# Two decoder blocks in one launch: who forms the low part of the split weights, and where the convolution's partial sums lie

## The chip, the cores and the metric

The kernel runs on one core of one Trainium2 chip. The metric is the device time of one launch in microseconds (us). Before the change three runs gave a median of 2038.83 us (2037.73 to 2039.31). The engines are called PE (matmul), PEld (its weight load), ACT (ScalarE), DVE (VectorE), POOL (GpSimd) and SP (which here only issues DMAs).

## The reference, cut to what matters

Fifteen phases follow each other on one activation matrix of 256 tokens by 1024 channels. Four are plain gated FFNs, two are FFNs with a short convolution over tokens, four are mixers (HGRN, latent attention, stick-breaking attention with pooling, gated linear attention), the rest are norms, gates and small projections. The two FFN forms are these:

```python
def _swiglu(h, w_in, w_out):
    gate, up = jnp.split(h @ w_in, 2, axis=-1)
    return (jax.nn.silu(gate) * up) @ w_out
# conv FFN: (gate, up) = split(h @ w_up); each of their channels goes through
#   y[t] = w0*u[t-2] + w1*u[t-1] + w2*u[t] + b
# and then silu(gate) * up @ w_down
```

The FFN hidden width is 2816, worked off in 11 groups of 256.

## The kernel before, in words

Everything is float32. A product keeps the accuracy of float32 by splitting both operands in a high part, rounded to the matmul's format, and a low part, which is the rest: `hi` = round(w), `lo` = w - hi. Each 128x128 weight tile then takes three matmuls (L328: a_hi with w_hi, L329: a_lo with w_hi, L330: a_hi with w_lo), each over 256 tokens.

**The weight stream.** All weights come as one sequence of units of up to 16 tiles (128 x 2048 floats, 1 MB). Three slots take them in turn; each slot has `raw`, `w_hi` and `w_lo`. For each unit:

- SP issues the DMA into `raw` (L2105) once the rest of the unit three places earlier has been formed, which is the last reader of that slot's `raw`.
- ACT rounds it to `w_hi` (L282, `round_unit`) once PE has used the unit three places earlier (`unit_used`) and the DMA has landed.
- The rest `w_lo` = raw - w_hi is formed by DVE (L302, `dve_rest`, one instruction over the unit) for the units of the loops of the six FFN phases, 180 of them, and by POOL (L2146, pieces of `REST_COLS` = 512 columns) for all other units: first and last units of the FFNs and all units of the other phases.
- PE waits for it (`use_tiles`, L317) on one of three semaphores `lo_ready0` to `lo_ready2`, one for each slot.

**An FFN phase** (`pe_ffn`, `act_ffn`, `dve_ffn`). `.first` brings the up and gate projection of group 0. Then ten iterations of `.loop`, three units each: unit 0 is the gate half of the next group (into PSUM bank 0 of `wk`), unit 1 its up half (bank 1), unit 2 the down projection of the present group (into `acc`, four banks). `.last` is the down projection of group 10. For each group DVE moves the two halves out of PSUM times the norm's factor (L684, L692), ACT takes silu (L637), DVE multiplies (L725, `h_val`), ACT rounds (L645, L647, `h_hi`), DVE takes the rest (L728, `h_lo`). Each engine's instructions stand in a fixed order written out by hand. DVE's rests of the next iteration's units stand inside this chain: unit 0's between L684 and L692, those of units 1 and 2 ahead of L725 or behind L728. ACT's order for one iteration is: round unit 0, round unit 1, silu, `h_hi`, round unit 2.

**The convolution** (L629 on ACT, L705 and L714 on DVE). For each half and each of its two channel tiles ACT forms w2*u[t]+b (`cv[0]`, `cv[1]`), DVE adds w1*u[t-1] (into `cv[2]`, `cv[3]`) and w0*u[t-2] (into `cv[4]`, `cv[5]`). All six lie in SBUF in `work`. L725 multiplies silu(`cv[4]`) with `cv[5]`.

**In the first phase, ffn0**, the rotary angles are computed: DVE (`dve_angles`, L1299 to L1309, 18 instructions on 256 columns, each waiting for the one ahead) directly behind group 0, and ACT the two sines (L1315) ahead of its rounding of unit 0 of the loop's second iteration.

Of the kernel before, what the change touches and what calls it, by code (L numbers as in the profile page):

```python
# [19 lines left out]
F32 = mybir.dt.float32  # L20
# [159 lines left out]
def build(nc, weights, xT, pT, positions, params, pool_w, w_a2, consts, level_mask, out, phases=PHASES):  # L180
# [14 lines left out]
    with ExitStack() as ctx:  # L195
# [99 lines left out]
        rests_on_dve = [ph[1] + ".loop" for ph in phases if ph[0] in ("ffn", "conv")]  # L295

        def dve_rest(v, seg, i, k):

            slot = stream_at(seg, i, k)[0]
            n = seg.T * P  # L300
            v.wait_ge(S("hi_ready"), seg.unit(i, k) + 1)
            nc.vector.tensor_tensor(w_lo[slot][:, 0:n], raw[slot][:, 0:n], w_hi[slot][:, 0:n].bitcast(F32),  # L302
                                    ALU.subtract).then_inc(S(f"lo_ready{slot}"), 1)

# [4 lines left out]
        def use_tiles(pe, seg, i, first, handlers, signal=None, at_tile=None):  # L309


            n_real = len(seg.tiles(0))
            for t, handler in enumerate(handlers, first):
                k, at = divmod(t, seg.T)
                slot, turn = stream_at(seg, i, k)
                if at == 0:
                    pe.wait_ge(S(f"lo_ready{slot}"), turn + 1)  # L317
                cols = slice(at * P, at * P + P)
                last = handler(w_hi[slot][:, cols], w_lo[slot][:, cols])
                if at == seg.T - 1 or t == n_real - 1:  # L320
                    last.then_inc(S("unit_used"), 1)
                elif t == at_tile:
                    last.then_inc(S(signal), 1)
# [288 lines left out]
        cv = [work[:, 1544 + 512 * q:2056 + 512 * q].rearrange("p (n t) -> p n t", n=2) for q in range(6)]  # L612

        def act_ffn(act, name, conv):
# [4 lines left out]
            def group(j):  # L619

                if conv:
                    for half in range(2):
                        act.wait_ge(S("up_read"), 2 * (n0 + j) + 1 + half)
                        src = (ff_gate, ff_up)[half]
                        need(act, "conv_one", 4 * (c0 + j) - 4 + 2 * half + 2)
                        for n in range(2):
                            tile = j * 2 + (22 * half + n)
                            col = (tile + 44 * conv_index[name]) * 4
                            nc.scalar.activation(cv[half][:, n, :], src[:, n, 2:258], ACT.Identity, scale=param("conv", col + 2),  # L629
                                                 bias=param("conv", col + 3)).then_inc(S("conv_last"), 1)  # L630
                    act.wait_ge(S("conv_two"), 4 * (c0 + j) + 2)
                    need(act, "h_ready", n0 + j)
                    nc.scalar.activation(ff_act, cv[4], ACT.Silu).then_inc(S("silu"), 1)
                else:
                    act.wait_ge(S("up_read"), 2 * (n0 + j) + 1)
                    need(act, "h_ready", n0 + j)
                    nc.scalar.activation(ff_act, ff_gate[:, :, 0:SEQ], ACT.Silu).then_inc(S("silu"), 1)  # L637

            def hidden(j, used, half_used=0):
                act.wait_ge(S("h_ready"), n0 + j + 1)  # L640
                if type(j) is int and j == 0:
                    need(act, "unit_used", used)
                else:
                    act.wait_ge(S("half_out_used"), half_used)
                nc.scalar.activation(h_hi[:, 0, :], h_val[:, 0, :], ACT.Copy).then_inc(S("h_hi_ready"), 1)  # L645
                need(act, "unit_used", used)
                nc.scalar.activation(h_hi[:, 1, :], h_val[:, 1, :], ACT.Copy).then_inc(S("h_hi_ready"), 1)  # L647
# [22 lines left out]
        def dve_ffn(v, name, conv):  # L670
# [5 lines left out]
            def group(seg, i, j, ahead=()):  # L676
# [8 lines left out]
                if 0 in ahead:  # L685
                    dve_rest(v, loop, j, 0)
# [6 lines left out]
                if not conv:  # L693
                    for k in (1, 2):
                        if k in ahead[:-1]:
                            dve_rest(v, loop, j, k)
                if conv:
                    for half in range(2):
                        src = (ff_gate, ff_up)[half]
                        for n in range(2):  # L700
                            col = (j * 2 + (22 * half + n) + 44 * conv_index[name]) * 4
                            v.wait_ge(S("conv_last"), 4 * (c0 + j) + 2 * half + n + 1)
                            v.wait_ge(S("up_read"), 2 * (n0 + j) + 1 + half)
                            need(v, "conv_two", 4 * (c0 + j) - 4 + 2 * half + n + 1)
                            nc.vector.scalar_tensor_tensor(cv[2 + half][:, n, :], src[:, n, 1:257], param("conv", col + 1),  # L705
                                                           cv[half][:, n, :], ALU.mult, ALU.add).then_inc(S("conv_one"), 1)
                        if half == 0:
                            need(v, "silu", n0 + j)
                        else:
                            need(v, "h_ready", n0 + j)  # L710
                        for n in range(2):
                            col = (j * 2 + (22 * half + n) + 44 * conv_index[name]) * 4
                            v.wait_ge(S("conv_one"), 4 * (c0 + j) + 2 * half + n + 1)
                            nc.vector.scalar_tensor_tensor(cv[4 + half][:, n, :], src[:, n, 0:256], param("conv", col),  # L714
                                                           cv[2 + half][:, n, :], ALU.mult, ALU.add).then_inc(S("conv_two"), 1)
                    for k in (1, 2):
                        if k in ahead[:-1]:
                            dve_rest(v, loop, j, k)
# [6 lines left out]
                nc.vector.tensor_tensor(h_val[:, :, :], ff_act, cv[5] if conv else ff_up[:, :, 0:SEQ], ALU.mult).then_inc(S("h_ready"), 1)  # L725
                for k in range(2):
                    v.wait_ge(S("h_hi_ready"), 2 * (n0 + j) + (k + 1))
                    nc.vector.tensor_tensor(h_lo[:, k, :], h_val[:, k, :], h_hi[:, k, :].bitcast(F32), ALU.subtract).then_inc(S("h_lo_ready"), 1)  # L728
                if 2 in ahead[-1:]:
                    dve_rest(v, loop, j, 2)  # L730

            dve_rest(v, loop, 0, 0)
# [6 lines left out]
            group(first, 0, 0, ahead=(1, 2, None))  # L739
            if name == angles_in:  # L740
                dve_angles(v)
            with v.Fori(0, NJ - 2) as j:
                group(loop, j, j + 1, ahead=(0, 1, 2))
            group(loop, NJ - 2, NJ - 1)
# [1350 lines left out]
        def _(sp):  # L2095

            tables_behind = segs[angles_in + ".loop"] if angles_in else next(iter(segs.values()))
            for s in segs.values():
                w = weights[s.name]

                def load(i, k, row, turn):

                    slot = stream_at(s, i, k)[0]
                    need(sp, f"lo_ready{slot}", turn)
                    sp.dma_start(raw[slot][:, 0:s.T * P], w[row]).then_inc(S(f"raw_landed{slot}"), 16)  # L2105
                straight = s.n if s.n == 1 else int(s.base < SLOTS)
                for i in range(straight):
                    for k in range(s.per):
                        load(i, k, i * s.per + k, stream_at(s, i, k)[1])
# [4 lines left out]
                if s.n > straight:  # L2114
                    with sp.Fori(straight, s.n) as i:
                        rows = [sp.snap(i * s.per + k) for k in range(s.per)]
                        turns = [sp.snap(i * (s.per // SLOTS) + (s.base + k) // SLOTS) for k in range(s.per)]
                        for k in range(s.per):
                            load(i, k, rows[k], turns[k])
# [14 lines left out]
        def _(g):  # L2134
            nc.gpsimd.memset(zero[:, :].bitcast(F32), 0.0).then_inc(S("zero_ready"), 1)
            nc.gpsimd.memset(eps[:, :], EPS).then_inc(S("eps_ready"), 1)
            for s in segs.values():
                if s.name in rests_on_dve:
                    continue

                def rest(i, k):
# [6 lines left out]
                    last.then_inc(S(f"lo_ready{slot}"), 1)  # L2148
# [189 lines left out]
```

## Time and profile before

| | us |
|---|---|
| median of three runs | 2038.83 |
| the profiled execution, whole | 2033.37 |
| its span in the trace | 2031.5 |
| PE busy in it | 1886.8 |
| POOL busy in it | 538.0 |

The profiled execution is one run, 5.5 us (0.27%) below the median of the three. "Busy" of PE counts matmuls, which overlap each other. A row of the timeline tells when an instruction or a merged stretch of the same instructions began, how long it took, and in brackets how long its engine had idled ahead of it and what released it.

### The profile page before, as it was taken

The page shows a single profiled execution, that of the slowest core. Times are in us where ns is not written, and L with a number is a line of the kernel's source. Part 1 is how long each engine was busy: PE and PEld are TensorE (multiplying, and loading weights), DVE is VectorE, ACT ScalarE, POOL GpSimd, SP SyncE. Part 2 cuts the span into 40 slices and gives each one's busy share as a digit, 9 for nine tenths or more (in the row PEclk, how much of TensorE's full clock was granted, in tenths as well). Part 3 has the DMA queues.
Part 4 walks back from the last instruction along what each step waited for, and adds up shares of the span by engine and source line. Part 5 has one row for each costly group of instructions (what it writes and reads, how often), then busy time and mean ns, then how long its engine had stood idle before and what let it go on. Part 6 is the DMA issues. An engine that isn't in the chain of part 4 may idle for free.

```text
span 2031.5 us, 37971 instructions
## 1 busy us (share of the span) xinstructions
PE 1886.8 (93%) x14978; PEld 1839.2 (91%) x14978; DVE 1182.1 (58%) x1708; ACT 971.8 (48%) x1108; POOL 538.0 (26%) x427
## 2 busy tenths in 40 slices
PE   7999799889998799989998999879789999989999
PEld 7999789879998799987897999878789999989999
DVE  6654778755553555544555555463367774337776
ACT  5443667653444743352334444453355555545554
POOL 2002546610005300054552000564310016570001
PEclk9999999989998899998999999889899998999999
DMA  6556323335543455532333555242225452343553
GB/s 224 198 186 223 111 103 108 119 108 184 185 163 98 149 203 180 183 119 78 124 117 111 191 186 174 88 157 83 104 107 186 184 195 97 110 166 130 183 180 116
DMA packets 47025, 300.05 MB, mean 148 GB/s; under 512 B 5216, under 2 KB 5600, under 8 KB 18800
## 3 DMA queue, kind: packets, MB, share of 16 engines
q1 hardware_dynamic: 46960, 299.15, 41.6%
q8 instruction: 44, 0.72, 0.1%
q14 instruction: 21, 0.17, 0.0%
HBM read 298.08 MB, written 1.05 MB: 147 GB/s over the span
## 4 chain that ended last, share of the span: by engine, by line
PE 67%; issue 16%; POOL 7%; DVE 7%; ACT 3%; DMA 1%; POOLq 0%; SPq 0%; ACTq 0%; DVEq 0%
PE wk L328 12%; PE wk L330 12%; PE wk L329 12%; POOL w_lo L2146 7%; PE acc L328 6%; PE acc L330 6%; PE acc L329 6%; PE wk L339 2%; PE wk L340 2%; PE wk L338 2%; DVE x_lo L516 1%; ACT w_hi L282 1%; DVE sumsq L530 1%; PE wk L1383 1%; PE wk L1381 1%
## 5 line engine op out<-in xcount | busy, mean ns | idle before, releaser
L2146 POOL TENSOR_TENSOR w_lo<-raw,w_hi 128x512 fp32r<-128x512 f32 (+2 forms) x421 | 537.2, 1308 | 1478.7 <-ACT w_hi L282 1478.7
L328 PE MATMUL wk<-x_hi,w_hi 128*128 128x256 f32 x2688 | 777.0, 289 | 45.1 <-DVE x_lo L516 22.7
L282 ACT ACTIVATE w_hi<-raw 128x2048 fp32r<-128x2048 f32 (+6 forms) x313 | 538.0, 1726 | 524.0 <-PE wk L330 393.3
L329 PE MATMUL wk<-x_lo,w_hi 128*128 128x256 f32 x2688 | 768.6, 286 | 0.0
L330 PE MATMUL wk<-x_hi,w_lo 128*128 128x256 f32 x2688 | 768.5, 286 | 0.0
L328 PEld LDWEIGHTS wk<-x_hi,w_hi 128*128 128x128 f32 x2688 | 524.5, 195 | 51.9 <-DVE x_lo L516 24.5
L329 PEld LDWEIGHTS wk<-x_lo,w_hi 128*128 128x128 f32 x2688 | 524.3, 195 | 0.4
L330 PEld LDWEIGHTS wk<-x_hi,w_lo 128*128 128x128 f32 x2688 | 523.6, 195 | 0.0
L302 DVE TENSOR_TENSOR w_lo<-raw,w_hi 128x2048 fp32r<-128x2048 f32 x180 | 411.8, 2290 | 160.3 <-ACT w_hi L282 160.3
L328 PE MATMUL acc<-h_hi,w_hi 128*128 128x256 f32 x1376 | 393.1, 286 | 27.3 <-DVE h_lo L1084 10.3
L329 PE MATMUL acc<-h_lo,w_hi 128*128 128x256 f32 x1376 | 388.5, 282 | 0.0
L330 PE MATMUL acc<-h_hi,w_lo 128*128 128x256 f32 x1376 | 388.1, 282 | 0.0
L328 PEld LDWEIGHTS acc<-h_hi,w_hi 128*128 128x128 f32 x1376 | 263.5, 191 | 30.2 <-DVE h_lo L1084 11.6
L330 PEld LDWEIGHTS acc<-h_hi,w_lo 128*128 128x128 f32 x1376 | 263.3, 191 | 0.0
L329 PEld LDWEIGHTS acc<-h_lo,w_hi 128*128 128x128 f32 x1376 | 262.7, 191 | 0.2
L645 ACT ACTIVATE h_hi<-h_val 128x256 fp32r<-128x256 f32 x66 | 27.6, 417 | 187.1 <-DVE h_val L725 187.1
L338 PE MATMUL wk<-w_hi,x_hi 128*128 128x128 f32 x384 | 106.3, 277 | 0.0
L339 PE MATMUL wk<-w_lo,x_hi 128*128 128x128 f32 x384 | 105.6, 275 | 0.0
L340 PE MATMUL wk<-w_hi,x_lo 128*128 128x128 f32 x384 | 105.5, 275 | 0.0
L692 DVE TENSOR_TENSOR work<-wk,rstd 128x512 f32<-128x512 f32 x66 | 45.6, 691 | 88.9 <-PE wk L330 88.9
L728 DVE TENSOR_TENSOR h_lo<-h_val,h_hi 128x256 fp32r<-128x256 f32 x132 | 55.3, 436 | 51.9 <-ACT h_hi L645 35.6
L684 DVE TENSOR_TENSOR work<-wk,rstd 128x512 f32<-128x512 f32 x66 | 45.5, 689 | 55.5 <-PE wk L330 45.4
(285 smaller groups left out, 2028.3 us busy)
## 6 DMA issues: line engine op xcount, KB each, us to landing
raw<-w_ffn_loop SPq DMA_DIRECT2D x120, 1024.0 KB, 4.8
raw<-w_conv_loop SPq DMA_DIRECT2D x60, 1024.0 KB, 4.8
raw<-w_hgrn_loop SPq DMA_DIRECT2D x18, 896.0 KB, 4.5
raw<-w_mla_loop SPq DMA_DIRECT2D x18, 768.0 KB, 4.2
raw<-w_ple SPq DMA_DIRECT2D x24, 448.0 KB, 3.2
raw<-w_odd_loop SPq DMA_DIRECT2D x12, 704.0 KB, 4.0
raw<-w_ffn_first SPq DMA_DIRECT2D x6, 1024.0 KB, 4.8
raw<-w_even_loop SPq DMA_DIRECT2D x6, 1024.0 KB, 4.7
```

The source lines that it names most:

```text
L282: nc.scalar.activation(w_hi[slot][:, 0:seg.T * P], raw[slot][:, 0:seg.T * P], ACT.Copy).then_inc(S("hi_ready"), 1)
L302: nc.vector.tensor_tensor(w_lo[slot][:, 0:n], raw[slot][:, 0:n], w_hi[slot][:, 0:n].bitcast(F32), ALU.subtract).then_inc(S(f"lo_ready{slot ...
L328: nc.tensor.matmul(dst, hi, a_hi, start=start, stop=False, skip_group_check=True)
L329: nc.tensor.matmul(dst, hi, a_lo, start=False, stop=False, skip_group_check=True)
L330: return nc.tensor.matmul(dst, lo, a_hi, start=False, stop=stop, skip_group_check=True)
L338: nc.tensor.matmul(dst_of(b), a_hi[:, tok], hi, start=start and b == 0, stop=False, skip_group_check=True)
L339: nc.tensor.matmul(dst_of(b), a_hi[:, tok], lo, start=False, stop=False, skip_group_check=True)
L340: last = nc.tensor.matmul(dst_of(b), a_lo[:, tok], hi, start=False, stop=True, skip_group_check=True)
L684: nc.vector.tensor_tensor(ff_gate[:, :, o:o + SEQ], bank[0], over_tokens(rstd[:, :], 2), ALU.mult).then_inc(S("up_read"), 1)
L692: nc.vector.tensor_tensor(ff_up[:, :, o:o + SEQ], bank[1], over_tokens(rstd[:, :], 2), ALU.mult).then_inc(S("up_read"), 1)
L728: nc.vector.tensor_tensor(h_lo[:, k, :], h_val[:, k, :], h_hi[:, k, :].bitcast(F32), ALU.subtract).then_inc(S("h_lo_ready"), 1)
L2146: last = nc.gpsimd.tensor_tensor(w_lo[slot][:, a:b], raw[slot][:, a:b], w_hi[slot][:, a:b].bitcast(F32), ALU.subtract)
```

## The change

All rests are formed by POOL, in pieces of 512 columns; `dve_rest` and its calls go. One semaphore `lo_ready`, counted over all units, takes the place of the three. The convolution's partial sums lie in the two free PSUM banks of `wk` (2 and 3), and each step writes over its operand: `cv` has two members for six. In the convolution phases the product of silu and up is written to `cv[0]` in place of `h_val`, and both `h_lo` steps wait for both `h_hi` steps.

```diff
-        def dve_rest(v, seg, i, k):
-            slot = stream_at(seg, i, k)[0]
-            n = seg.T * P
-            v.wait_ge(S("hi_ready"), seg.unit(i, k) + 1)
-            nc.vector.tensor_tensor(w_lo[slot][:, 0:n], raw[slot][:, 0:n], w_hi[slot][:, 0:n].bitcast(F32),
-                                    ALU.subtract).then_inc(S(f"lo_ready{slot}"), 1)
...
-                    pe.wait_ge(S(f"lo_ready{slot}"), turn + 1)
+                    pe.wait_ge(S("lo_ready"), seg.unit(i, k) + 1)
...
-        cv = [work[:, 1544 + 512 * q:2056 + 512 * q].rearrange("p (n t) -> p n t", n=2) for q in range(6)]
+        cv = [wk[:, 2 + half, :].rearrange("p (n t) -> p n t", n=2) for half in range(2)]
...
-                        need(act, "conv_one", 4 * (c0 + j) - 4 + 2 * half + 2)
+                        need(act, "h_lo_ready" if half == 0 else "h_ready", (2 if half == 0 else 1) * (n0 + j))
...
-                    nc.scalar.activation(ff_act, cv[4], ACT.Silu).then_inc(S("silu"), 1)
+                    nc.scalar.activation(ff_act, cv[0], ACT.Silu).then_inc(S("silu"), 1)
...
-                nc.scalar.activation(h_hi[:, 0, :], h_val[:, 0, :], ACT.Copy).then_inc(S("h_hi_ready"), 1)
+                nc.scalar.activation(h_hi[:, 0, :], h_src[:, 0, :], ACT.Copy).then_inc(S("h_hi_ready"), 1)
...
-                if 0 in ahead:
-                    dve_rest(v, loop, j, 0)
...
-                            v.wait_ge(S("conv_last"), 4 * (c0 + j) + 2 * half + n + 1)
+                            v.wait_ge(S("conv_last"), 4 * (c0 + j) + 2 * half + 2)
...
-                            nc.vector.scalar_tensor_tensor(cv[4 + half][:, n, :], src[:, n, 0:256], param("conv", col),
-                                                           cv[2 + half][:, n, :], ALU.mult, ALU.add).then_inc(S("conv_two"), 1)
+                            nc.vector.scalar_tensor_tensor(cv[half][:, n, :], src[:, n, 0:256], param("conv", col),
+                                                           cv[half][:, n, :], ALU.mult, ALU.add).then_inc(S("conv_two"), 1)
...
-                nc.vector.tensor_tensor(h_val[:, :, :], ff_act, cv[5] if conv else ff_up[:, :, 0:SEQ], ALU.mult).then_inc(S("h_ready"), 1)
+                h_dst = cv[0] if conv else h_val
+                nc.vector.tensor_tensor(h_dst[:, :, :], ff_act, cv[1] if conv else ff_up[:, :, 0:SEQ], ALU.mult).then_inc(S("h_ready"), 1)
...
-                    v.wait_ge(S("h_hi_ready"), 2 * (n0 + j) + (k + 1))
+                    v.wait_ge(S("h_hi_ready"), 2 * (n0 + j) + (2 if conv else k + 1))
...
-            dve_rest(v, loop, 0, 0)
             v.wait_ge(S("rstd_ready"), 2 * norm_index[name] + 2)
...
-                    need(sp, f"lo_ready{slot}", turn)
+                    need(sp, "lo_ready", free_at)
...
-                if s.name in rests_on_dve:
-                    continue
...
-                    last.then_inc(S(f"lo_ready{slot}"), 1)
+                    last.then_inc(S("lo_ready"), 1)
```

## Rows read from the trace of the kernel before

**Rows 1.** The page: the span, and busy time, share and instructions of engines.
```profile
span 2031.5 us, 37971 instructions
...
PE 1886.8 (93%) x14978; PEld 1839.2 (91%) x14978; DVE 1182.1 (58%) x1708; ACT 971.8 (48%) x1108; POOL 538.0 (26%) x427
```
**Rows 2.** The page: the chain that ended last, share of the span by engine.
```profile
PE 67%; issue 16%; POOL 7%; DVE 7%; ACT 3%; DMA 1%; POOLq 0%; SPq 0%; ACTq 0%; DVEq 0%
```
**Rows 3.** Stretches: us; PE, PEld, DVE, ACT, POOL busy (instructions); clock, DMA, GB/s.
```profile
1425.00:1429.00 4.00, 4.00 (x36) 4.00 (x35) 2.23 (x4) 2.19 (x3) 4.00 (x4) 1.00 0.36 147
62.50:79.60 17.10, 17.10 (x145) 17.10 (x145) 9.65 (x8) 6.99 (x6) 0.00 (x0) 1.00 0.52 183
425.90:431.20 5.30, 5.27 (x24) 5.27 (x25) 3.00 (x6) 2.01 (x5) 0.00 (x0) 0.50 0.50 190
1677.20:1680.70 3.50, 3.50 (x19) 3.50 (x18) 0.00 (x0) 0.64 (x1) 2.78 (x3) 0.51 0.02 5
```
**Rows 4.** Timeline of PE, whole kernel: matmuls behind an idle stretch.
```profile
45.28 0.39 PE L328 MATMUL wk<-x_hi,w_hi 128*128 128x256 f32 x1 [1.01 <-DVE w_lo L302]
...
425.93 0.58 PE L328 MATMUL acc<-h_hi,w_hi 128*128 128x256 f32 x1 [7.38 <-DVE h_lo L1084]
...
1091.72 0.38 PE L328 MATMUL acc<-h_hi,w_hi 128*128 128x256 f32 x1 [2.65 <-DVE h_lo L1520]
...
1506.94 0.35 PE L328 MATMUL wk<-x_hi,w_hi 128*128 128x256 f32 x1 [1.56 <-DVE w_lo L302]
...
1676.24 0.39 PE L328 MATMUL acc<-h_hi,w_hi 128*128 128x256 f32 x1 [3.05 <-DVE h_lo L728]
...
2021.94 0.39 PE L328 MATMUL acc<-h_hi,w_hi 128*128 128x256 f32 x1 [0.69 <-DVE h_lo L728]
```
**Rows 5.** DVE's rests as a group of instructions, and POOL's timeline at 1690 us.
```profile
L302 DVE TENSOR_TENSOR w_lo<-raw,w_hi 128x2048 fp32r<-128x2048 f32 x180 | 411.8, 2290 | 160.3 <-ACT w_hi L282 160.3
...
1690.05 14.95 POOL L2146 TENSOR_TENSOR w_lo<-raw,w_hi 128x512 fp32r<-128x512 f32 x12 [7.11 <-ACT w_hi L282]
```
**Rows 6.** Timeline of ACT in one iteration of ffn0's loop: rounding of units.
```profile
68.52 1.91 ACT L282 ACTIVATE w_hi<-raw 128x2048 fp32r<-128x2048 f32 x1 [3.54 <-PE wk L330]
74.28 1.92 ACT L282 ACTIVATE w_hi<-raw 128x2048 fp32r<-128x2048 f32 x1 [3.85 <-PE wk L330]
...
85.70 1.91 ACT L282 ACTIVATE w_hi<-raw 128x2048 fp32r<-128x2048 f32 x1 [3.54 <-PE wk L330]
```
**Rows 7.** Timeline: DVE with POOL idle (first), and DVE and POOL together.
```profile
10.68 0.48 DVE L516 SCALAR_TENSOR_TENSOR x_lo<-x,par,x_hi 128x256 fp32r<-128x256 f32 x1
...
246.78 1.30 DVE L1024 TENSOR_SCALAR work<-work,small 128x256 f32<-128x256 f32 x1
...
1337.58 1.49 DVE L516 SCALAR_TENSOR_TENSOR x_lo<-x,small,x_hi 128x256 fp32r<-128x256 f32 x1
...
1338.75 1.46 POOL L2146 TENSOR_TENSOR w_lo<-raw,w_hi 128x512 fp32r<-128x512 f32 x1
```
**Rows 8.** Timeline of ACT and DVE in the opening of ffn0.
```profile
25.74 3.70 ACT L282 ACTIVATE w_hi<-raw 128x2048 fp32r<-128x2048 f32 x2
...
30.75 0.64 ACT L637 ACTIVATE work<-work 128x512 f32<-128x512 f32 x1
...
34.64 0.29 DVE L1302 TENSOR_SCALAR tmp<-tmp 128x256 f32<-128x256 f32 x1
...
40.68 0.42 ACT L1315 ACTIVATE cos<-cos 128x256 f32<-128x256 f32 x1 [2.61 <-DVE cos L1309]
41.00 3.70 ACT L282 ACTIVATE w_hi<-raw 128x2048 fp32r<-128x2048 f32 x2
```
**Rows 9.** Timeline in conv0: ACT's opening, DVE's last group; then L684's group.
```profile
1490.58 3.69 ACT L282 ACTIVATE w_hi<-raw 128x2048 fp32r<-128x2048 f32 x2
...
1670.67 1.51 DVE L705 SCALAR_TENSOR_TENSOR work<-work,par 128x256 f32<-128x256 f32 x1
...
L684 DVE TENSOR_TENSOR work<-wk,rstd 128x512 f32<-128x512 f32 x66 | 45.5, 689 | 55.5 <-PE wk L330 45.4
```

## What the change will do to the time

> **What bounds the kernel.** I read the page first: PE is busy 93% of the span, POOL 26% [rows 1], and the chain that ended last lies 67% on PE [rows 2]; the 16% "issue" in it is time in which PE's next matmul waits for nothing. Then the stretches. In a loop of an FFN phase PE has no idle time at all: 145 matmuls in 17.10 us, 0.118 us each, at clock 1.00 (2.4 GHz) [rows 3]. The reader is to see that nothing taken from DVE can shorten these loops, which are 60 iterations of 144 matmuls. So I went through PE's timeline for its idle stretches and kept those that this change touches [rows 4]: 1.01 us in ffn0 (waiting for a rest by DVE), 1.56 us in the opening of conv0 (the same; a second of 1.56 stands at 1854.99 in conv1), 3.05 us at the end of conv0 and 0.69 us at the end of conv1 (both waiting for `h_lo`). All other idle time of PE lies in mixers, gates and norms, where POOL made the rests already.
>
> **Rests move from DVE to POOL.** 180 units, 2.29 us each on DVE, 411.8 us in all [rows 5]. On POOL twelve pieces of 512 took 14.95 us, 1.245 each, so a unit takes 4.98 us [rows 5] and POOL gets 180 x 4.98 = 897 us more. Is it hidden? In the loop ACT begins to round unit 0 at 68.52 and again 17.18 us later, unit 1 at 74.28 [rows 6]; it starts when PE has just finished with that slot. PE comes back to the slot after the two other units, 2 x 5.7 = 11.4 us later. Rounding takes 1.9 and the rest 5.0, which leaves 4.5 us; the rest by DVE left 7.2. POOL's own load is 3 x 4.98 = 14.9 of 17.18 us, and the starts are 5.8 apart, so no queue builds up. SP's load into `raw` waits for the rest, so it comes 2.7 us later; it is issued some 10 us before ACT wants it, against a landing of 4.8. Cost in the loops: 0.
>
> **Does POOL disturb others?** With POOL at work in a whole stretch PE made 36 matmuls in 4.00 us, clock 1.00 [rows 3], so PE isn't slowed (0 to 0). DVE is: an x_lo of 256 columns took 0.48 us with POOL idle and 1.49 beside it, eight in a row, while each of POOL's pieces went from 1.245 to 1.46 [rows 7]. A tensor_scalar took 1.30 for 0.29 [rows 7, 8]. One DVE instruction of this kind thus costs up to 1.0 us, and a piece of POOL's 0.2. In an FFN iteration L725 and the two L728 are of this kind (two operands in SBUF). They cost POOL 3 x 0.2 and end some 3 us later at most, but the 2.29 us of the rest ahead of L725 are gone, and PE wants `h_lo` only at the end of the up half. Hidden.
>
> The Trainium skill speaks against the change in "GPSIMD Engine Reference", 4.1 Engine selection: elementwise work on a tile belongs on VectorE, GpSimd being about twice as slow; its table in 3.1 has 4497 ns against 2293 for 2048 columns. The rows have 4.98 against 2.29. By the page's figure a unit would have 5.0 us to spare where the row leaves 4.5, and the sum stays as it is; its advice would decide the matter only if the rests were on PE's path, which is the second rival below.
>
> **ffn0's opening.** Here the cover is missing. ACT rounds unit 0 of the second iteration (u7) only behind the sine of the angles (40.68), at 41.00 [rows 8], and PE started on it at 45.28, after 1.01 us of idling [rows 4]. What is late next? Three terms. (a) The angles: silu ends at 31.39 [rows 8], L725 could start 0.7 us earlier than it did. But POOL has two rests to form from 27.7, both units' rounding starting at 25.74 [rows 8]: 8 pieces, busy until 38. L725, two L728 and the first two of the angles' 18 instructions fall into this; each waits for a piece, 1.0 us each, 5 in all. Rounding of u7 then starts at 41.00 - 0.7 + 5.0 = 45.3 and ends at 47.2. (b) The rest: 4.98 plus 2 or 3 disturbed pieces (0.5) on POOL, so it ends at 52.7. PE starts 52.7 - 45.28 = 7.4 us later. (c) The clock: PE has then idled 8.4 us. Behind 7.38 us of idling the first matmul took 0.58 [rows 4] and the next 5.30 us had clock 0.50 (1.2 GHz) with 24 matmuls, which at 0.118 take 2.8: 2.5 us lost [rows 3]. Behind 2.65 us of idling the matmul took 0.38 [rows 4]. Sum +9.9. Bounds: without any collision 40.3 + 1.9 + 5.0 = 47.2 and no fall of the clock, +1.9; with two more waiting instructions +12.
>
> The Trainium skill has a rule on this in "SBUF — State Buffer", Who interferes with whom: of GpSimd and a VectorE instruction with two SBUF inputs the one that comes first has the shared ports for its whole instruction and the other fully blocks. Taken by itself it would let a wait be as long as a whole piece, 1.25 us for each of the five, and (a) would be 6.2. The row of x_lo shows 1.0, and the sum uses that.
>
> **The convolution phases.** (d) Openings: ACT had rounded units 0 and 1 by 1494.3 [rows 9], while DVE got to unit 1's rest behind the eight convolution steps, and PE waited 1.56 us. POOL forms unit 0's rest from 1492.5 to 1497.5 and unit 1's to 1502.5, and PE wants it at 1505.4. Gone: 2 x 1.56 = -3.1. (e) End of conv0: two L705 took 1.5 each beside POOL (one at 1670.67 is shown [rows 9]). With `cv` in PSUM one operand alone is in SBUF; the instruction of that sort that I have a row for, L684 (512 columns from PSUM), has 0.689 as the mean of 66 [rows 9], so few or none of them waited. That saves 2.0, less 0.3 since `h_lo` now waits for both `h_hi`, less 0.4 since L705 waits for both L629 of its half: -1.3. The idle time falls from 3.05 to 1.75, so PE should keep its clock; the fall behind the 3.05 cost 3.50 us for 19 matmuls [rows 3], 1.3 above 19 x 0.118. Together -2.6; bounds 0 and -4.3. (f) End of conv1: at most the 0.69; I take -0.5. No row shows ACT or DVE writing to PSUM in place; its nearest rows are reads from PSUM at the same speed, so 0, and in the loops it is hidden by 5 us anyway.
>
> **Sum:** +9.9 - 3.1 - 2.6 - 0.5 = +3.7 us on the profiled 2031.5 (2033.37 whole), 0.18%. Carried over to the median: 2038.83 + 3.7 = 2042.5 us.
>
> **The rivals.**
> Second: POOL becomes the bound of the loops. Place: each of 60 iterations. It decides once POOL's twelve pieces take more than 17.18 us, that is 1.43 each; if every piece were disturbed as in the x_lo stretch (1.46), they would take 17.5, +0.35 x 40 in the plain FFNs, whose DVE chain has the two-operand instructions: +14 on top, 2056 us. Against it: three such instructions for twelve pieces. The skill's advice above is this case.
> Third: ffn0's stall comes and the convolution pays nothing back, since PSUM as destination or the added waits cost what the contention did: +9.9 - 3.1 + 0 = +6.8, to +9.9 if unit 1's rest is late on POOL too. 2046 to 2049. For it: no row for PSUM as destination. Against: the openings' idle time was a wait for a rest and nothing else.
> Fourth, the faster end: the angles slip between POOL's pieces, +1.9 in ffn0, and the convolution pays all: 1.9 - 3.1 - 4.3 - 0.7 = -6; 2033 us. Against: the row of eight x_lo, of which none slipped through.
> That the change does nothing of what it says I leave out: the instructions plainly change engine.
>
> **Chances.** The forecast 0.64, own range -1 to +7; second 0.08; third 0.17; fourth 0.11. About 0.2% (4 us) is what a measurement can tell from no change. The forecast's own sum lies just inside: of its 0.64 I count 0.40 as within and 0.24 as slower. Slower: 0.24 + 0.08 + 0.15 = 0.47. Faster: 0.07 of the fourth. Same: the rest, 0.46. The range leaves out the second rival and the tail of the fourth: 2035 to 2049.
>
> **What would show it.** In the new trace: POOL busy about 1435 us; PE without idle time in the loops; a wait of PE of some 8 us near 52 on POOL's w_lo with clock 0.50 behind it; no waits at conv openings; less than 2 us at the end of conv0 and no fall of the clock there; L516, L725, L728 beside POOL at 1.0 to 1.5. Wrong it is if PE waits for POOL inside loops, or if the wait near 45 has stayed short.

## The result, and the profile after the change

| | before | after |
|---|---|---|
| median, us (11 runs each) | 2038.09 (2036.31 to 2039.74) | 2044.18 (2039.12 to 2047.53) |
| profiled execution, whole, us | 2033.37 | 2044.90 |
| its span, us | 2031.5 | 2043.1 |
| POOL busy in it, us | 538.0 | 1476.9 |
| granted clock, mean | 0.964 | 0.958 |

The ratio is 1.0025 (95% interval 1.0016 to 1.0034): +5.1 us, 3.3 to 6.9, slower by a little more than this kernel's measurement can tell from nothing; the medians alone differ by 6.1. The forecast was +3.7.

The page of the kernel after, its lines that answer to [rows 1, 2] and to L302's in [rows 5]:

```profile
span 2043.1 us, 38773 instructions
...
PE 1893.1 (93%) x14978; PEld 1844.2 (90%) x14978; DVE 838.7 (41%) x1528; ACT 970.7 (48%) x1108; POOL 1476.9 (72%) x1147
...
PE 67%; POOL 15%; issue 9%; DVE 5%; ACT 2%; DMA 1%; POOLq 0%; SPq 0%; DVEq 0%; ACTq 0%
...
L2117 POOL TENSOR_TENSOR w_lo<-raw,w_hi 128x512 fp32r<-128x512 f32 (+2 forms) x1141 | 1476.2, 1327 | 552.5 <-ACT w_hi L282 549.7
```

939 us of work went to POOL, the span grew by 11.6 us, and PE's share of the chain stayed at 67% (POOL's rose from 7% to 15%): nearly all of it is hidden. The places where it isn't are again found in PE's timeline, behind idle stretches (line numbers are some ten lower now: L318 is the old L328, L706 the old L728). They answer to 45.28, 1676.24 and 2021.94 of [rows 4]:

```profile
53.03 0.58 PE L318 MATMUL wk<-x_hi,w_hi 128*128 128x256 f32 x1 [8.18 <-POOL w_lo L2117]
...
1690.14 0.38 PE L318 MATMUL acc<-h_hi,w_hi 128*128 128x256 f32 x1 [2.08 <-DVE h_lo L706]
...
2033.55 0.39 PE L318 MATMUL acc<-h_hi,w_hi 128*128 128x256 f32 x1 [0.93 <-DVE h_lo L706]
```

The waits of 1.56 us in the openings of conv0 and conv1 have no counterpart. How the 8.18 us arise is told by DVE, ACT and POOL in ffn0's opening (timelines of the kernel after, in this order):

```profile
31.70 1.84 DVE L703 TENSOR_TENSOR h_val<-work 128x512 f32<-128x512 f32 x1 [4.34 <-ACT work L626]
34.02 2.40 DVE L706 TENSOR_TENSOR h_lo<-h_val,h_hi 128x256 fp32r<-128x256 f32 x2 [0.48 <-ACT h_hi L636]
36.34 1.39 DVE L1273 CAST tmp<-pos_i 128x256 f32<-128x256 int32 x1
37.76 1.27 DVE L1274 TENSOR_SCALAR tmp<-tmp,cst 128x256 f32<-128x256 f32 x1
39.06 0.29 DVE L1276 TENSOR_SCALAR tmp<-tmp 128x256 f32<-128x256 f32 x1
...
45.43 3.69 ACT L282 ACTIVATE w_hi<-raw 128x2048 fp32r<-128x2048 f32 x2
...
27.93 10.95 POOL L2117 TENSOR_TENSOR w_lo<-raw,w_hi 128x512 fp32r<-128x512 f32 x8 [0.55 <-ACT w_hi L282]
47.40 13.19 POOL L2117 TENSOR_TENSOR w_lo<-raw,w_hi 128x512 fp32r<-128x512 f32 x10 [8.52 <-ACT w_hi L282]
```

POOL is busy from 27.93 to 38.88. The five DVE instructions that fall into it are stretched (L1274 takes 1.27 us; the next of its kind, with POOL idle, 0.29), so the angles end late, so ACT's rounding behind the sines starts at 45.43 in place of 41.00 [rows 8], so POOL starts at 47.40 and PE at 53.03. The clock behind it, and at the end of conv0 (stretches of the kernel after, columns as in [rows 3]):

```profile
1690.10:1693.60 3.50, 3.46 (x17) 3.46 (x18) 0.32 (x1) 1.32 (x1) 2.10 (x2) 0.56 0.56 234
53.00:59.20 6.20, 6.17 (x29) 6.17 (x30) 0.26 (x1) 0.00 (x1) 6.20 (x5) 0.52 0.48 169
```

Behind 8.18 us of idling PE ran at 1.2 GHz (clock 0.52): 29 matmuls in 6.20 us that take 3.4 at 0.118 each, 2.8 us lost. Behind 2.08 us at the end of conv0 it fell too, as it did before: 17 matmuls in 3.50 us.

### The profile page after: what moved, and what is told of

It is laid out like the page before. It is cut to its first block, busy times and chain, and to the rows that moved or that the text cites. A ratio compares the mean times of both kernels' runs of the same rounds, so it can differ in the third digit from the quotient of the medians.

```text
span 2043.1 us, 38773 instructions
## 1 busy us (share of the span) xinstructions
PE 1893.1 (93%) x14978; PEld 1844.2 (90%) x14978; DVE 838.7 (41%) x1528; ACT 970.7 (48%) x1108; POOL 1476.9 (72%) x1147
## 4 chain that ended last, share of the span: by engine, by line
PE 67%; POOL 15%; issue 9%; DVE 5%; ACT 2%; DMA 1%; POOLq 0%; SPq 0%; DVEq 0%; ACTq 0%
POOL w_lo L2117 15%; PE wk L318 13%; PE wk L320 12%; PE wk L319 12%; PE acc L318 6%; PE acc L320 6%; PE acc L319 6%; PE wk L329 2%; PE wk L330 2%; PE wk L328 2%; DVE sumsq L520 1%; DVE x_lo L506 1%; PE wk L1357 1%; PE wk L1355 1%; ACT w_hi L282 1%
## 5 line engine op out<-in xcount | busy, mean ns | idle before, releaser
L2117 POOL TENSOR_TENSOR w_lo<-raw,w_hi 128x512 fp32r<-128x512 f32 (+2 forms) x1141 | 1476.2, 1327 | 552.5 <-ACT w_hi L282 549.7
L318 PE MATMUL wk<-x_hi,w_hi 128*128 128x256 f32 x2688 | 778.4, 290 | 52.0 <-DVE x_lo L506 24.0
L318 PEld LDWEIGHTS wk<-x_hi,w_hi 128*128 128x128 f32 x2688 | 525.6, 196 | 59.4 <-DVE x_lo L506 26.1
L318 PE MATMUL acc<-h_hi,w_hi 128*128 128x256 f32 x1376 | 392.7, 285 | 26.6 <-DVE h_lo L1058 10.3
L318 PEld LDWEIGHTS acc<-h_hi,w_hi 128*128 128x128 f32 x1376 | 263.4, 191 | 29.5 <-DVE h_lo L1058 11.6
L328 PE MATMUL wk<-w_hi,x_hi 128*128 128x128 f32 x384 | 106.3, 277 | 0.0
L703 DVE TENSOR_TENSOR h_val<-work 128x512 f32<-128x512 f32 x44 | 60.6, 1377 | 83.5 <-ACT work L626 73.9
L706 DVE TENSOR_TENSOR h_lo<-h_val,h_hi 128x256 fp32r<-128x256 f32 x88 | 69.7, 796 | 58.4 <-ACT h_hi L638 35.0
L328 PEld LDWEIGHTS wk<-w_hi,x_hi 128*128 128x128 f32 x384 | 73.7, 192 | 2.1 <-issue 2.0
```

The source lines that it names most:

```text
L318: nc.tensor.matmul(dst, hi, a_hi, start=start, stop=False, skip_group_check=True)
L328: nc.tensor.matmul(dst_of(b), a_hi[:, tok], hi, start=start and b == 0, stop=False, skip_group_check=True)
L703: nc.vector.tensor_tensor(h_dst[:, :, :], ff_act, cv[1] if conv else ff_up[:, :, 0:SEQ], ALU.mult).then_inc(S("h_ready"), 1)
L706: nc.vector.tensor_tensor(h_lo[:, k, :], h_dst[:, k, :], h_hi[:, k, :].bitcast(F32), ALU.subtract).then_inc(S("h_lo_ready"), 1)
L2117: last = nc.gpsimd.tensor_tensor(w_lo[slot][:, a:b], raw[slot][:, a:b], w_hi[slot][:, a:b].bitcast(F32), ALU.subtract)
```

## The experiments

The kernel before ran beside each set of runs on the same chip (medians 2037.98 to 2039.23); each ratio is against it.

### Which part costs what

**Only ffn0's rests to POOL.** In the kernel before, ffn0's loop leaves the list of those whose rests DVE forms; the convolution is untouched.

```diff
-        rests_on_dve = [ph[1] + ".loop" for ph in phases if ph[0] in ("ffn", "conv")]
+        rests_on_dve = [ph[1] + ".loop" for ph in phases if ph[0] == "conv" or ph[0] == "ffn" and ph[1] != "ffn0"]
```

> The kernel before with only the 30 rests of ffn0's loop on POOL. Theory (the stall behind the angles): PE waits for POOL's rest of the second iteration's first unit from about 44.6 to 53, then runs at half clock for some 5 us, +10 us against the kernel before (ratio 1.005). Rival (POOL's load costs a little everywhere, spread over the 180 units): 30/180 of the change's 5 to 6 us, about +1 us, ratio 1.0005.

2047.5 us, ratio 1.0045 (1.0030 to 1.0061): +9.2. PE's timeline has the wait of the kernel after:

```profile
52.67 0.58 PE L330 MATMUL wk<-x_hi,w_hi 128*128 128x256 f32 x1 [8.18 <-POOL w_lo L2148]
```

Nearly all that the change costs lies in ffn0.

**Only the other three plain FFNs' rests to POOL** (90 rests; the same line, with ffn0 and the convolutions kept).

> The kernel before with only the 90 rests of the loops of ffn1, ffn2 and ffn3 on POOL. Theory: hidden, 0 +- 1 us, PE without idle time in those three loops. Rival (POOL's load costs everywhere): half of the units, +2.5 to +3 us.

2038.46 us, ratio 1.0002 (0.9991 to 1.0014). 90 x 5 us of new POOL work cost nothing that this interval (-1.8 to +2.9 us) can tell: the loops hide it. The trace has one place that does pay, ahead of ffn2. The first rest of an FFN's loop is formed before the FFN begins. DVE made it at 699.58, behind its chain of the phase ahead; POOL makes it beside that chain (timelines of DVE and POOL in the kernel after; then PE before and after):

```profile
698.06 1.61 DVE L740 TENSOR_TENSOR work<-work,cos 128x256 f32<-128x256 f32 x1 [4.06 <-PE wk L1212]
...
685.79 14.99 POOL L2117 TENSOR_TENSOR w_lo<-raw,w_hi 128x512 fp32r<-128x512 f32 x12 [1.84 <-ACT w_hi L282]
...
691.87 0.55 PE L328 MATMUL wk<-x_hi,w_hi 128*128 128x256 f32 x1 [3.77 <-issue]
...
703.33 0.55 PE L318 MATMUL wk<-x_hi,w_hi 128*128 128x256 f32 x1 [5.31 <-issue]
```

That DVE step took 0.43 us in the kernel before, and PE's pause grew from 3.77 to 5.31 us. It is 3.77 in all five profiles in which DVE makes ffn2's rests, and 5.31 or 5.32 in four others in which POOL makes them, with 4.93 in a fifth (pieces of 512 columns).

**Only the convolution's part**: its 60 rests to POOL and the partial sums to PSUM.

> The kernel before with the 60 rests of both convolution phases on POOL and the convolution's partial sums in PSUM, all else as it was. Theory: the two waits of 1.56 us in the openings go, the wait at the end of conv0 falls from 3.05 to about 2 us, -4 to -6 us in all. Rival (POOL's load costs everywhere, the convolution pays nothing back): +1 to +2 us.

2033.79 us, ratio 0.9974 (0.9964 to 0.9984): -5.3. The three parts make 9.2 + 0 - 5.3 = +3.9, beside +5.1 measured for the whole.

**Both of the parts that don't cost**: the whole change, but ffn0's rests stay on DVE.

```diff
+        rests_on_dve = [ph[1] + ".loop" for ph in phases if ph[1] == "ffn0"]
```

> The whole change, save that the rests of ffn0's loop stay on DVE. Theory: the change is a sum of three parts, +9.2 (ffn0), 0 (the other FFNs), -5.3 (convolution), so without ffn0's it gives -5.3 against the kernel before, ratio 0.9974. Rival: the parts meet somewhere (the measured whole was 1.2 us above their sum), then it gives -4 or less.

2034.03 us, ratio 0.9976 (0.9966 to 0.9986): -4.9. The parts add up, and this version beats both kernels.

### Why the convolution's sums must lie in PSUM for that

**Sums in PSUM, rests left on DVE.**

> The kernel before with the convolution's partial sums in PSUM and all rests where they were. Theory: openings keep their waits of 1.56 us, the end of conv0 has 1.7 to 2.1 us for 3.05, so -1 to -2.5 us in all. Rival (PSUM as destination costs what the contention did): 0 or above.

2037.45 us, ratio 0.9997 (0.9984 to 1.0011): no difference that can be measured, where -1 to -2.5 us were expected. Its trace has the shorter pause at the end of conv0, 1.65 for 3.05 us, but 1.88 us of waiting in each opening, where the kernel before has 1.56.

**Rests on POOL, sums left in SBUF.**

> The kernel before with the 60 rests of the convolution phases on POOL and the partial sums left in SBUF. Theory (two operands in SBUF wait for POOL's piece): the eight convolution steps of a group take 1.4 us for 0.4, h_hi comes 8 us later, and with it rounding and rest of the third unit of an iteration; PE waits in the loops, some 2 to 5 us in each of 20 iterations, +40 to +100 us. Rival (the partial sums' place is of no account): as the variant with PSUM, -5 us.

2095.22 us, ratio 1.0281 (1.0256 to 1.0306): +57. The two convolution steps as groups of instructions, first with the sums in SBUF, then in the kernel with both:

```profile
L707 DVE SCALAR_TENSOR_TENSOR work<-work,par 128x256 f32<-128x256 f32 x88 | 120.1, 1404 | 43.0 <-ACT work L631 43.0
L716 DVE SCALAR_TENSOR_TENSOR work<-work,par 128x256 f32<-128x256 f32 x88 | 111.8, 1309 | 0.0
```

```profile
L707 DVE SCALAR_TENSOR_TENSOR wk<-work,par,wk 128x256 f32<-128x256 f32 x88 | 38.6, 485 | 49.2 <-ACT wk L631 49.2
L712 DVE SCALAR_TENSOR_TENSOR wk<-work,par,wk 128x256 f32<-128x256 f32 x88 | 38.5, 484 | 0.0
```

The same work of DVE takes 1.40 us a step beside POOL with two operands in SBUF, and 0.485 with one of them in PSUM. Eight steps an iteration make some 7 us, and the delay goes both ways: 40 us of a conv0 loop in the one kernel and in the other (stretches):

```profile
1540.00:1580.00 40.00, 36.16 (x288) 35.81 (x288) 26.30 (x26) 17.70 (x20) 32.40 (x25) 0.96 0.45 157
```

```profile
1540.00:1580.00 40.00, 40.00 (x338) 40.00 (x336) 14.00 (x31) 20.51 (x24) 33.70 (x28) 1.00 0.54 190
```

288 matmuls for 338, and POOL gets through 25 pieces for 28. PE's waits name the rest, not DVE:

```profile
PE acc L330 <- POOL w_lo L2148: 43.2, 17, 3.8
```

So neither half of the convolution's edit is worth anything alone; together they bring 5.3 us. The Trainium skill, "SBUF — State Buffer", Who interferes with whom, has a VectorE instruction with at most one SBUF input (outside its two-port modes) go unhindered beside GpSimd, and one with two contend with a GpSimd instruction that reads SBUF; both groups agree with it (0.485 and 1.40 us).

### How long a DVE instruction waits

Here only `REST_COLS` of the kernel after is changed.

```diff
-    REST_COLS = 512
+    REST_COLS = 256
```

> The changed kernel with POOL's pieces of 256 columns for 512. A piece of 256 has 0.75 us for 1.25 of 512, so a unit takes 5.8 for 5.0 us and the three of an iteration 17.4 for 17.18. Theory (POOL's second limit is its own throughput and decides from 17.18 on): PE waits for POOL in all 60 iterations, +0.3 to +1 us each, +18 to +60 us. Rival (shorter pieces release VectorE sooner and nothing else counts): a few us less than the changed kernel.

> The kernel after with POOL's pieces of 1024 columns. With 2048 the product of silu and up took 4.15 us in the mean and ended 0.55 us behind the POOL instruction, with 512 it took 1.38 us, with 256 4.09 us. Theory: a two-operand DVE instruction waits for the end of the one POOL instruction that is under way, so with 1024 columns (some 2.4 us each) it takes about 2.3 us in the mean, the angles and the mixers' chains wait accordingly, and the time is between those of 512 and 2048: +10 to +20 us against the kernel before. Rival: the wait depends on whether POOL's instructions follow each other without a gap, not on their size; then with fewer, longer ones the product's mean lies at 4 us again and the time at +30 us or more.

> The kernel after with one POOL instruction over a whole unit in place of four of 512 columns. Theory: a two-operand instruction of DVE waits for the POOL instruction that has begun. A unit then takes some 4.5 to 4.9 us on POOL, less than now, but each L703 and L706 can wait up to that long, against 0.4 to 1.0 us now; the chain up to h_lo has 5 us to spare, so waits on h_lo by 1 to 5 us appear in many iterations: +40 to +200 us against the kernel before. Rival: they share the port piece by piece of data, DVE's instructions take what they take now, and the shorter time of POOL gives 0 to -3 us against the kernel after.

| columns of a piece | us, median | ratio (95%) | one piece, ns | a whole unit, us | L703 on SBUF, mean ns | PE waits on DVE, us |
|---|---|---|---|---|---|---|
| 256 | 2107.46 | 1.0341 (1.0315 to 1.0367) | 765 | 6.12 | 4088 | 107.4 |
| 512 (the change) | 2044.18 | 1.0025 (1.0016 to 1.0034) | 1349 | 5.40 | 1377 | 113.3 |
| 1024 | 2055.17 | 1.0079 (1.0034 to 1.0125) | 2468 | 4.94 | 2344 | 126.8 |
| 2048 | 2072.18 | 1.0168 (1.0150 to 1.0185) | 4637 | 4.64 | 4146 | 139.5 |

A unit is the mean piece times 8, 4, 2 or 1, which counts somewhat too much, as the records of neighbouring pieces overlap: 41 pieces of 256 in a row took 29.50 us, 5.76 a unit. The last column adds up PE's waits with DVE as releaser. Two groups of 2048, and DVE and POOL in one iteration of it:

```profile
L2117 POOL TENSOR_TENSOR w_lo<-raw,w_hi 128x2048 fp32r<-128x2048 f32 x218 | 1007.2, 4637 | 446.5 <-ACT w_hi L282 444.0
...
L703 DVE TENSOR_TENSOR h_val<-work 128x512 f32<-128x512 f32 x44 | 182.4, 4146 | 83.5 <-ACT work L626 73.9 <-issue 9.6
...
104.97 4.69 DVE L703 TENSOR_TENSOR h_val<-work 128x512 f32<-128x512 f32 x1 [1.78 <-ACT work L626]
...
104.50 4.62 POOL L2117 TENSOR_TENSOR w_lo<-raw,w_hi 128x2048 fp32r<-128x2048 f32 x1 [0.17 <-ACT w_hi L282]
```

POOL's instruction ends at 109.12 and L703, which began 0.47 us behind its start, at 109.66: it did its own 0.55 us or so of work after POOL was through. The theory of the whole-instruction wait holds for this size. The same section of the Trainium skill calls the shared pair of ports an exclusive lock and says, of VectorE's two-port modes, that whoever issues first has the pair for its whole instruction; the 0.55 us behind POOL's end agree with it. The time moved less than the theory asked, +34 us for +40 or more, because the FFN loops' cover of 5 us takes the 4 us of L703 whole: no wait on `h_lo` of 0.4 us or more stands in ffn0's loop. What grew are PE's waits for DVE's chains elsewhere, 113.3 to 139.5 us. 1024 fell where the theory had it, +16 us and 2.34 us, though its set of runs scatters more than the others (an interval 0.9% wide).

256 came out at +69 us, above the +18 to +60 expected, and not by the way expected. POOL's time for three units does come close to the 17.18 us that PE takes for an iteration. But in the convolution's loops, with the same 24 pieces an iteration, POOL is busy 137 of 140 us and PE doesn't wait at all (a stretch of conv0's loop, columns as in [rows 3]):

```profile
1600.00:1740.00 140.00, 140.00 (x1176) 140.00 (x1175) 49.23 (x105) 72.06 (x81) 137.01 (x197) 1.00 0.52 184
```

So POOL's throughput alone costs nothing here, and this isn't yet the second rival of the prediction. The plain FFNs lose: eight iterations of ffn0's loop took 148.9 us for 137.4. There DVE has an instruction with two operands in SBUF, and it waits as long as with 2048 (timelines of DVE, POOL, ACT, POOL, PE):

```profile
104.93 8.71 DVE L703 TENSOR_TENSOR h_val<-work 128x512 f32<-128x512 f32 x1 [1.78 <-ACT work L626]
...
83.60 29.50 POOL L2117 TENSOR_TENSOR w_lo<-raw,w_hi 128x256 fp32r<-128x256 f32 x41
...
113.68 0.42 ACT L636 ACTIVATE h_hi<-h_val 128x256 fp32r<-128x256 f32 x1 [8.78 <-DVE h_val L703]
...
116.28 8.80 POOL L2117 TENSOR_TENSOR w_lo<-raw,w_hi 128x256 fp32r<-128x256 f32 x12 [3.19 <-ACT w_hi L282]
...
121.93 0.39 PE L318 MATMUL acc<-h_hi,w_hi 128*128 128x256 f32 x1 [2.33 <-POOL w_lo L2117]
```

L703 ended 0.54 us behind the last of a row of pieces (83.60 + 29.50 = 113.10), after some eleven of them. By the rule taken by itself it would have waited for the one under way, 0.8 us. ACT, which keeps its order, rounds the third unit only behind `h_hi`, POOL idles 3.19 us for it, and PE waits for that unit's rest. Why L703 got in between pieces of 512 and not, here, between these stays open.

### ffn0: which chain holds it

**Sines later.** ACT's two sines go from ahead of the loop to behind its ninth iteration, so the rounding no longer waits for the angles.

```diff
-            if name == angles_in:
-                act_angles(act)
...
             with act.Fori(0, NJ - 2) as j:
                 body(j)
+            if name == angles_in:
+                act_angles(act)
             body(NJ - 2)
```

> The changed kernel with ScalarE's two sines of the angles moved behind the ninth iteration of ffn0's loop, so that rounding of the second iteration's first unit no longer waits for them; VectorE's angle arithmetic stays. Theory: that unit's rest ends near 40, PE next waits for the gate bank until about 46 (VectorE frees it behind the angles), 7 us earlier than in the changed kernel, and keeps its clock: -9 us against the changed kernel, so -3 to -5 us against the kernel before. Rival (the time is lost elsewhere): as the changed kernel, +5 us.

2047.76 us, ratio 1.0046 (1.0032 to 1.0059): missed altogether. Timelines of DVE and PE:

```profile
42.17 1.40 DVE L1278 SCALAR_TENSOR_TENSOR tmp<-tmp 128x256 f32<-128x256 f32 x1
...
52.27 0.69 DVE L674 TENSOR_TENSOR work<-wk,rstd 128x512 f32<-128x512 f32 x1 [0.33 <-DVE cos L1282]
...
53.09 0.57 PE L318 MATMUL wk<-x_hi,w_hi 128*128 128x256 f32 x1 [9.02 <-DVE work L674]
```

With its rounding released POOL went on working, so ten of the angles' steps took 1.2 to 1.4 us each in place of 0.3 to 0.4. They ended at 51.9, DVE read bank 0 out only then, and PE, which writes the next gate half into that bank, started at 53.09. In the kernel after it was the stall itself that let sixteen of the eighteen steps run undisturbed. Two chains pass through the angles, and freeing one leaves the other with the same time.

**Angles and sines later**: DVE's steps too go behind the ninth iteration.

> The changed kernel with both the two sines on ScalarE and the 18 angle instructions on VectorE moved behind the ninth iteration of ffn0's loop. Theory, now with both halves of it (the first unit's rest is late behind the sine; with the sine moved alone POOL's rests beside the angle instructions stretch those until 52 and they hold PE's gate bank): neither is left near 45, PE goes on at 44.3 without idle time, -9 to -10.5 us against the changed kernel, -4 to -5 us against the kernel before. Rival (PE would wait for something third there, or the angles hold the last group as they held the second): less than -3 us against the changed kernel.

2039.87 us, ratio 1.0010 (0.9999 to 1.0021): 3 us back from 1.0025, of the 9 expected. The stall near 45 is gone, and the sines again hold a rounding, that of `.last`:

```profile
194.46 0.42 ACT L1289 ACTIVATE cos<-cos 128x256 f32<-128x256 f32 x1 [2.60 <-DVE cos L1283]
194.78 3.17 ACT L282 ACTIVATE w_hi<-raw 128x2048 fp32r<-128x2048 f32 x2
...
202.52 0.36 PE L318 MATMUL acc<-h_hi,w_hi 128*128 128x256 f32 x1 [3.67 <-POOL w_lo L2117]
```

That is 3.67 us of idling, and the lower clock behind it: the 48 matmuls of `.last` took 7.34 us for 5.86. Together some 5 us, most of the 6 that were left to find. It asks for a version in which neither engine's part of the angles has anything behind it.

**Angles spread**: six steps behind each of the first three iterations of the loop, the sines behind all of ffn0's roundings. `dve_angles` now takes the number of its part (not shown).

```diff
-                dve_angles(v)
-            with v.Fori(0, NJ - 1) as j:
-                group(loop, j, j + 1)
+                for part in range(3):
+                    group(loop, part, part + 1)
+                    dve_angles(v, part)
+                with v.Fori(3, NJ - 1) as j:
+                    group(loop, j, j + 1)
...
             body(NJ - 2)
+            if name == angles_in:
+                act_angles(act)
```

> The kernel after, with the 18 steps of the angles on the vector engine in three parts of six, one behind each of the first three iterations of ffn0's loop, and the two sines on ACT behind its last iteration, where ACT idles for 7 us. Theory: all that ffn0 loses is one chain, the angles between POOL's pieces and ACT's roundings waiting behind the sines. Six steps beside POOL take 6 x 1.3 = 8 us, from some 5 us ahead of the next gate read-out on; that read-out then comes 3 us late and nothing waits for it. So the 8 us wait near 45 to 53 goes, and none stands in its place: against the kernel after -10, against the kernel before -6 (the convolution's -5.3 and its own 1.0 us wait near 45). Rival: ffn0's opening is short of POOL's time whoever holds ACT, so a wait on w_lo near 50 stays and the gain is that of the angles' earlier move, 4 us against the kernel after, about 0 to +2 against the kernel before.

2031.42 us (2027.82 to 2038.05), ratio 0.9975 (0.9963 to 0.9987): -5.1 against the kernel before. Against the kernel after it is 1.0025 to 0.9975, 0.50% or 10 us, what the theory asked. DVE and POOL, and PE's waits on POOL's rests (us in all, times, longest):

```profile
50.28 1.28 DVE L1291 TENSOR_SCALAR tmp<-tmp 128x256 f32<-128x256 f32 x1
51.60 1.40 DVE L1292 SCALAR_TENSOR_TENSOR tmp<-tmp 128x256 f32<-128x256 f32 x1
53.03 0.69 DVE L674 TENSOR_TENSOR work<-wk,rstd 128x512 f32<-128x512 f32 x1
...
26.94 53.32 POOL L2129 TENSOR_TENSOR w_lo<-raw,w_hi 128x512 fp32r<-128x512 f32 x39 [0.60 <-ACT w_hi L282]
...
PE wk L318 <- POOL w_lo L2129: 6.4, 8, 1.3
```

Every step of the angles is as slow as in the missed run, POOL works without a gap for 53 us, and PE has no idle stretch of 0.4 us or more from 17.62 to 214 us. The collisions remain; they lie where nothing waits for them. This version has all rests on POOL and is as fast as the one that leaves ffn0's on DVE (0.9975 and 0.9976); 1 us that it was to gain over that is not to be seen in the intervals.

## Why the prediction was right and where not

- **Loops, 0**: held. No idle time of PE in them, and the run with 90 rests gives 0. But POOL is fuller than forecast: in 140 us of ffn0's loop (60 to 200) it was busy 130.2, which makes 16.0 us of the 17.18 for 14.9, a cover of 7% against the second rival; in all it was busy 1476.9 us for the 1435 forecast.
- **ffn0's opening, +9.9**: held step by step. Five disturbed instructions, rounding at 45.43 (45.3 forecast), PE at 53.03 (52.7), 2.8 us to the clock (2.5). PE comes 7.75 us later than at 45.28, but 0.58 of that it had brought along (it stopped at 44.85 and not at 44.27), so the opening adds 7.17 us of idling. The 50 matmuls behind it took 8.69 us for 6.10. Together that is +9.8; the run of ffn0 alone gives +9.2 (6.1 to 12.4).
- **The convolution's openings, -3.1**: held, both waits are gone. Between the same two matmuls it makes 1.7 us each, -3.4.
- **The norm ahead of ffn2**: left out. The prediction put it down that POOL made the rests already wherever PE idles in mixers, gates and norms. That isn't so for the first rest of an FFN's loop, and ahead of ffn2 it costs 1.5 us of idling, 0.9 with what the clock gave back behind it in this pair of profiles.
- **The end of conv0, -2.6**: this step failed, in its size, on both of its terms. Forecast were an idle time of 1.75 us and a clock that stays. It was 2.08, and the clock fell as before: the 24 matmuls behind the pause took 4.46 us, and 4.48 in the kernel before. So -1.0, and nothing from the clock. DVE's chain from the up half's read-out to the product did get shorter, by 1.3 us (from 7.01 to 5.71 between the two starts) where 1.6 were forecast; the wait for both `h_hi` took 0.24 back. In the run of the convolution's part alone the idle time was 1.65 and the clock stayed, 29 matmuls in the stretch behind it. But PE, early now, waited a second time, 48 matmuls later, for an x_lo that DVE makes beside POOL (0.87 us for the two steps in the kernel after, where POOL is through by then). The stretch, then timelines of DVE and PE in that run:

```profile
1678.50:1682.00 3.50, 3.47 (x29) 3.48 (x30) 0.30 (x1) 1.32 (x1) 2.11 (x2) 1.00 0.65 269
...
1683.68 1.93 DVE L518 SCALAR_TENSOR_TENSOR x_lo<-x,par,x_hi 128x256 fp32r<-128x256 f32 x2
...
1685.26 0.38 PE L330 MATMUL wk<-x_hi,w_hi 128*128 128x256 f32 x1 [0.82 <-DVE x_lo L518]
```

  From the pause on, 114 matmuls took 14.74 us there, and 15.24 in the kernel before. So a clock that stays is worth 0.5 us here and not the 1.3 that the prediction took for it. Nor does the length of the pause settle it: the clock stayed in four profiles with 1.65 us, in the pieces of 256 columns with 2.08 and in the run of the 90 rests with 2.98; it fell in five others with 2.07 or 2.08 and in those with 2.97, 3.05 and 4.89. Of the 0.43 us between 1.65 and 2.08, 0.34 stands in DVE's chain from the up half to the product (5.37 and 5.71).
- **The end of conv1, -0.5**: wrong in sign. The idle time went from 0.69 to 0.93 us. DVE's chain got shorter by 0.6 us (4.65 to 4.04 between the same two starts), but the wait for both `h_hi` cost more, 0.76, than the 0.3 that I charged at conv0: `h_lo` starts 1.24 us behind the product's end, where it was 0.48.

```profile
2033.07 0.76 DVE L706 TENSOR_TENSOR h_lo<-wk,h_hi 128x256 fp32r<-128x256 f32 x2 [1.24 <-ACT h_hi L638]
```

  The second `h_hi` itself waited for PE to release its place, 0.40 us. A wait that joins two events is to be charged with the later one's own releaser, and I had charged only the length of the second instruction.

- **The rivals.** POOL as the bound of the loops fell with the run of the 90 rests, the convolution that pays nothing with the -5.3 of its own run, and the angles that slip between POOL's pieces with the start at 53.03. The measured +5.1 lies between the forecast and the third rival's +6.8; of that rival one piece came true, the added wait that at the end of conv1 cost more than what it was charged with.

Summed by rows: +9.8 - 3.4 + 0.9 - 1.0 + 0.2 = +6.5 us, inside 3.3 to 6.9. The forecast lay 2.8 us below: 1.6 in the end of conv0, 0.9 in the place left out, 0.7 in the end of conv1, less 0.3 in the convolution's openings and 0.1 in ffn0's. The three larger misses lie to one side and nothing made up for them: that the forecast stands so near to the measured +5.1 is in part luck. The two profiled executions differ by 11.5 us; 4.7 and 3.0 of that arise at two places in the latent attention, told below, and what is left are shifts of up to 1.7 us to either side. The change edits nothing at these places.

## What to carry to other kernels

Work given to POOL costs its collisions with DVE and not its busy time: list the DVE instructions with two operands in SBUF (and the casts and scalar steps that were as slow here) that run beside it, those beside work fetched ahead of its phase too, and either move an operand to PSUM or put them where 5 to 10 us of cover lie. Where a stall is resolved, look for the second chain through the same instructions, and for the next wait behind it, before the gain is counted. And the size of POOL's pieces had an optimum here, with both neighbours worse: larger ones made DVE wait longer, smaller ones followed each other without a gap and shut DVE out of the FFN's chain.

## What the hardware did that I had not expected

**The clock behind one and the same pause.** In the latent attention PE idles 2.44 us for ACT's `rstd` in every kernel here. In the profile of before the clock stayed up behind it and in that of after it fell (PE's timelines and stretches, before and then after):

```profile
900.68 0.38 PE L328 MATMUL wk<-c_hi,w_hi 128*128 128x256 f32 x1 [2.44 <-ACT rstd L493]
...
900.60:911.40 10.80, 6.12 (x45) 5.57 (x45) 3.56 (x7) 7.07 (x10) 3.21 (x3) 0.90 0.41 146
```

```profile
911.43 0.38 PE L318 MATMUL wk<-c_hi,w_hi 128*128 128x256 f32 x1 [2.44 <-ACT rstd L483]
...
911.40:926.80 15.40, 10.78 (x44) 9.52 (x44) 3.56 (x7) 6.99 (x9) 3.20 (x3) 0.64 0.31 102
```

The same work took 10.8 and 15.4 us. Over the fourteen profiles of this study it took, from that matmul to the next one behind a pause, 10.7 twice (before, and the sums in SBUF), 12.3 three times and 14.9 to 15.5 nine times; none has an edit in this phase, the size of POOL's pieces aside. Some 50 us later 100 matmuls took 14.2 us in three profiles, before among them, and 17.1 to 18.1 in the others (granted clock 1.00 from 944.3 to 954 in the profile before, 0.66 from 959.5 to 969.5 in that of after). So the profile on which I made the sum was one in which both places cost nothing, and it lies 5.5 us below the median of its own kernel. A difference of 5 us between two profiled executions says nothing until such places are taken out.

**DVE kept out by short pieces.** An L703 of 8.71 us beside POOL's pieces of 0.765: longer than beside one instruction of 4.6 us. In the convolution's loops, where DVE's instructions have at most one operand in SBUF, rows just as dense cost PE nothing.
